# A mixture-of-experts layer: the experts' order made on the chip, and four leftover blocks computed together

**Profile.** The page is one execution under the profiler, slowest core; times in us unless marked ns, Lnnn a source line. Parts: engine busy times, 40 slices in busy tenths (PEclk is TensorE's granted clock), DMA queues, the critical chain, the costliest instruction groups (busy, mean ns, idle before and its releaser), DMA issues.

```text
span 1921.3 us, 30030 instructions
## 1 busy us (share of the span) xinstructions
PE 1851.9 (96%) x9141; PEld 1403.4 (73%) x9142; DVE 1160.7 (60%) x2169; ACT 755.2 (39%) x1391; POOL 238.3 (12%) x337
## 2 busy tenths in 40 slices
PE   5999999999899999999899999999899999999987
PEld 2778777877567777777688888886677777777732
DVE  3788888888620000003555555557678888888748
ACT  3444444444410000013111122222577777777622
POOL 0100000000000000000111110012222222222111
PEclk8999999999899999999999999999999999999989
DMA  9322222222565555546644444337889665789977
GB/s 380 107 82 112 111 88 81 112 111 84 211 249 186 189 188 194 192 155 255 241 144 144 151 153 150 134 131 274 286 307 319 206 205 192 283 286 364 328 300 317
DMA packets 177674, 384.40 MB, mean 200 GB/s; under 512 B 32008, under 2 KB 105880, under 8 KB 170396
## 3 DMA queue, kind: packets, MB, share of 16 engines
q1 hardware_dynamic: 139836, 321.28, 46.2%
q0 software_dynamic: 20608, 53.89, 7.4%
q10 hardware_dynamic: 17184, 8.66, 1.5%
HBM read 298.38 MB, written 105.30 MB: 210 GB/s over the span
## 4 chain that ended last, share of the span: by engine, by line
PE 63%; DMA 3%; DVE 3%; issue 1%; ACT 1%; ACTq 1%; POOL 0%; DVEq 0%; POOLq 0%; SPq 0%
PE bank L165 17%; PE bank L167 17%; PE bank L166 17%; PE bank L2757 4%; PE bank L2722 2%; PE bank L1999 2%; DMA gathered<-h_rows,row_tokens 1%; DMA mixer_parts<-oT_split 1%; ACTq L2318 1%; PE bank L1304 1%; PE bank L2059 1%; PE bank L2818 1%; DVE expert_gate_up L2699 1%; DMA gathered<-weighted_rows 0%; PE bank L2745 0%
## 5 line engine op out<-in xcount | busy, mean ns | idle before, releaser
L2625 DVE TENSOR_TENSOR gate_up_lo<-expert_gate_up,gate_up_hi 128x2048 fp32r<-128x2048 f32 x94 | 214.6, 2287 | 12.2 <-ACT gate_up_hi L2503 11.5
L2503 ACT CAST gate_up_hi<-expert_gate_up 128x2048 fp32r x94 | 180.6, 1924 | 77.3 <-issue 73.6
L1213 DVE SCALAR_TENSOR_TENSOR ma_rows<-tanh_rows,bank 128x512 f32<-128x512 f32 x32 | 20.6, 684 | 310.3 <-PE bank L167 159.9
L165 PE MATMUL bank<-w_mix_hi,hT_hi 128*128 128x512 f32 (+3 forms) x544 | 203.2, 374 | 3.8 <-DVE hT_lo L607 2.5
L166 PE MATMUL bank<-w_mix_hi,hT_lo 128*128 128x512 f32 (+3 forms) x544 | 198.6, 365 | 0.0
L167 PE MATMUL bank<-w_mix_lo,hT_hi 128*128 128x512 f32 (+3 forms) x544 | 198.4, 365 | 0.0
L165 PE MATMUL bank<-gate_up_hi,gathered_T_hi 128*128 128x512 f32 x384 | 154.8, 403 | 4.8 <-DVE gathered_T_lo L2616 2.7
L167 PE MATMUL bank<-gate_up_lo,gathered_T_hi 128*128 128x512 f32 x384 | 150.6, 392 | 0.0
L166 PE MATMUL bank<-gate_up_hi,gathered_T_lo 128*128 128x512 f32 x384 | 150.1, 391 | 0.0
L165 PEld LDWEIGHTS bank<-w_mix_hi,hT_hi 128*128 128x128 f32 (+1 forms) x544 | 100.6, 185 | 36.8 <-issue 20.3
L167 PEld LDWEIGHTS bank<-w_mix_lo,hT_hi 128*128 128x128 f32 (+1 forms) x544 | 100.6, 185 | 19.1
(11 more groups left out here) (416 smaller groups left out, 3933.4 us busy)
## 6 DMA issues: line engine op xcount, KB each, us to landing
expert_gate_up<-in_w_gate SPq DMA_DIRECT2D x33, 1024.0 KB, 7.2
expert_gate_up<-in_w_up SPq DMA_DIRECT2D x33, 1024.0 KB, 9.4
expert_down<-in_w_down SPq DMA_DIRECT2D x32, 1024.0 KB
h_parts<-hT_split SPq DMA_DIRECT2D x16, 1024.0 KB, 5.2
mixer_parts<-oT_split SPq DMA_DIRECT2D x32, 512.0 KB, 8.2
w_ada_part<-in_w_ada SPq DMA_DIRECT2D x16, 1024.0 KB, 10.6
h_parts_b<-hT_split SPq DMA_DIRECT2D x16, 1024.0 KB, 4.8
expert_down<-weighted_rows SPq DMA_DIRECT2D x12, 1024.0 KB, 8.4
```

The source lines that it names most:

```text
L165: nc_mm(out, left[0], right[0], start=first, stop=False)
L1213: last = nc.vector.scalar_tensor_tensor(out=ma[:, par, at], in0=tg[:, at], scalar=1.0, in1=ps[2 + n][:, :], op0=ALU.add, op1=ALU.mult)
L2503: nc.scalar.copy(wg[par][0][:, n * HG:(n + 1) * HG], ring[:, bass.ds(slot * GU + n * HG, HG)]).then_inc(w_hi, 1)
L2625: nc.vector.tensor_tensor(wg[par][1][:, at], ring[:, bass.ds(slot * GU + n * HG, HG)], wg[par][0][:, at].bitcast(F32), ALU.subtract).then_ ...
```

**Starting point.**

| what | us |
|---|---|
| median of 3 runs | 1918.33 |
| lowest and highest | 1917.55, 1921.04 |
| span of the profiled execution | 1921.3 |
| TensorE busy in it | 1851.9 (96%) |
| VectorE, ScalarE, GpSimd busy | 1160.7, 755.2, 238.3 |
| DMA: 384.40 MB, mean over the span | 200 GB/s |

**Task.**

```
def routed_experts(h, idx, wts, w_gate, w_up, w_down):
    ...
    def one_group(args):
        xg, e = args
        return (jax.nn.silu(xg @ w_gate[e]) * (xg @ w_up[e])) @ w_down[e]
    ...
    y_sorted = yb[dest] * wts.reshape(-1)[order][:, None]
    return jax.ops.segment_sum(y_sorted, tok_sorted, num_segments=n)
...
x = x + gate2 * y
...
y_prompt, y_sample = rms_norm(x, normf_g)
```

**Change tried.** The order of the experts is no longer that of their numbers. VectorE looks at how many slots of each expert's last block are filled, leaving out the first four experts, and picks the four with the fewest. These four go to the end of the order; where such a last block holds at most 32 slots, it is taken out of the list. A second list says which expert stands at which place, and where its leftover slots lie in the table; the weight loads follow it. Behind the loop the four leftovers, 32 slots each, are one block: gathered together, turned, and multiplied in full float32 (no split) by the weights that the four last experts left in the ring, each in a column group of 32 of the array. Its result is scattered like any other block's. The rows of x1 lay partly in the ring's slots; now they lie where the split weights were, and are loaded when the last two blocks have gone through gate and up. The closing sums' semaphores are shared with earlier stages.

```diff
...
+        step(nc.vector.tensor_scalar(order, experts_row, float(FIXED), -1.0e6, ALU.is_lt, ALU.mult))
+        step(nc.vector.tensor_tensor(order, order, experts_row, ALU.subtract))
...
+        step(nc.vector.tensor_copy(blocks, ni[:, :]))
+        step(nc.vector.scalar_tensor_tensor(out=left, in0=blocks, scalar=float(-P), in1=n, op0=ALU.mult, op1=ALU.add))
+        step(nc.vector.scalar_tensor_tensor(out=key, in0=left, scalar=float(-NE), in1=order, op0=ALU.mult, op1=ALU.add))
+        step(nc.vector.max(top, key))
+        step(nc.vector.tensor_scalar(work[:, THERE, second], key, top[:, QUAD - 1:QUAD], None, ALU.is_ge))
+        chosen = work[:, THERE, second]
+        step(nc.vector.scalar_tensor_tensor(out=order, in0=left, scalar=float(SLOTS_IN_QUAD - 1), in1=chosen, op0=ALU.is_le, op1=ALU.mult))
+        step(nc.vector.scalar_tensor_tensor(out=n, in0=blocks, scalar=1.0, in1=order, op0=ALU.max, op1=ALU.subtract))
+        step(nc.vector.tensor_tensor(work[:, BLOCKS, second], n, chosen, ALU.mult))
+        step(nc.vector.tensor_tensor(work[:, BLOCKS, first], n, work[:, BLOCKS, second], ALU.subtract))
+        step(nc.vector.tensor_scalar(work[:, THERE, first], chosen, -1.0, 1.0, ALU.mult, ALU.add))
+        step(nc.vector.tensor_tensor_scan(work[:, ENDS, :], work[:, BLOCKS, :], work[:, ZERO, :], 0.0, ALU.add, ALU.add))
...
         ahead["silu"](dve, 1)
         dve.wait_ge(moved, 1)
-        step(nc.vector.tensor_copy(lists[:, :], ps[4][0:1, 0:3 * P]))
+        step(nc.vector.tensor_copy(lists[:, 0:3 * P], ps[4][0:1, 0:3 * P]))
         nc.vector.tensor_scalar(lists[:, 0:P], lists[:, 0:P], RING - 1, None, ALU.bitwise_and).then_inc(ready["lists"], 1)
+        dve.wait_ge(moved, 2)
+        nc.vector.tensor_copy(lists[:, 3 * P:], ps[7][0:1, 0:3 * NE]).then_inc(ready["lists"], 1)
...
+        pe.wait_ge(listed, 2)
+        for k in range(3):
+            last = nc.tensor.matmul(ps[7][0:1, k * NE:(k + 1) * NE], f[:, 6 + k:7 + k], kept["ident"][:, 0:NE], start=True, stop=True)
+        last.then_inc(moved, 1)
...
+    rows = [spare[:, k, :] for k in range(NT)] + [slot(1)[:, 0, :]]
...
+    def by_place(eng, field, place, low, high):
+
+        at = 3 * P + field * NE + place
+        ap = lists[0:1, at:at + 1] if isinstance(at, int) else lists[0:1, bass.ds(at, 1)]
+        return eng.value_load(ap, min_val=low, max_val=high)
...
-            load_gate_up(sp, a, ring, n, slot, w_in[slot])
+            load_gate_up(sp, a, ring, expert_at(n), slot, w_in[slot])
...
-        for n, e in ((0, NE - 4), (1, NE - 2)):
-            wait_apart(sp, w_lo, last_block(e) * 2, passed)
-            for k in range(4):
-                at = 4 * n + k
-                sp.dma_start(x1(at, P), s["x1"][at * P:(at + 1) * P, :]).then_inc(x1_in, 16)
-            if n == 0:
-                wait_apart(sp, w_lo, last_block(NE - 3) * 2, passed)
-                sp.dma_start(gates[0], s["ada"][0:1, GATE2 * D:].to_broadcast([P, D])).then_inc(gates_in, 16)
-                sp.dma_start(gates[1][0:MS, :], s["ada"][1:1 + DEC_B, GATE2 * D:].unsqueeze(1)
-                             .to_broadcast([DEC_B, DEC_T, D])).then_inc(gates_in, 16)
-                sp.dma_start(gates[2], a["normf_g"].unsqueeze(0).to_broadcast([P, D])).then_inc(gates_in, 16)
         fore, total = listed(sp, REST, 0), listed(sp, TOTAL, 0)
-        wait_apart(sp, w_lo, fore * 4 + 8, passed)
-        for at in range(NX, NS):
-            sp.dma_start(x1(at, P), s["x1"][at * P:(at + 1) * P, :]).then_inc(late_in[0], 16)
-        wait_apart(sp, gu, fore * 2 + 4, passed)
-        for at in range(NS, NT + 1):
-            m = P if at < NT else MS
-            sp.dma_start(x1(at, m), s["x1"][at * P:at * P + m, :]).then_inc(late_in[1], 16)
-        wait_apart(sp, stored[0], fore * 16 + 32, passed)
+        for n in range(2):
+            wait_apart(sp, gu, fore * 2 + 3 + n, passed)
+            for at in range(n * NX, (n + 1) * NX):
+                sp.dma_start(x1(at, P), s["x1"][at * P:(at + 1) * P, :]).then_inc(late_in[n], 16)
+        wait_apart(sp, q_tensor, Q_GATE_UP, passed)
+        sp.dma_start(gates[0], s["ada"][0:1, GATE2 * D:].to_broadcast([P, D])).then_inc(gates_in, 16)
+        sp.dma_start(gates[2], a["normf_g"].unsqueeze(0).to_broadcast([P, D])).then_inc(gates_in, 16)
+        sp.dma_start(gates[1][0:MS, :], s["ada"][1:1 + DEC_B, GATE2 * D:].unsqueeze(1)
+                     .to_broadcast([DEC_B, DEC_T, D])).then_inc(gates_in, 16)
+        sp.dma_start(x1(NT, MS), s["x1"][NT * P:NT * P + MS, :]).then_inc(gates_in, 16)
+        wait_apart(sp, stored[0], fore * 16 + 48, passed)
...
+        wait_apart(pool, x_turned, fore * 2 + 3, passed)
+        wait_apart(pool, q_rows_in, 16 * QUAD, passed)
+        pool.indirect_dma_start(out=xg[:, 0, :], out_offset=None, in_=s["h2"],
+                                in_offset=bass.IndirectOffsetOnAxis(ap=quad_rows[:, 0:1].bitcast(U32), axis=0),
+                                bounds_check=TOKENS - 1, oob_is_err=False).then_inc(q_x_in, 16)
         for n, slot in enumerate(LAST):
             scatter(fore * 2 + 2 + n - 1, slot)
+        wait_apart(pool, q_scalar, Q_Y, passed)
+        pool.indirect_dma_start(out=s["y2"], out_offset=bass.IndirectOffsetOnAxis(ap=quad_rows[:, 1:2].bitcast(U32), axis=0),
+                                in_=y[:, 0, :], in_offset=None,
+                                bounds_check=2 * TOKENS - 1, oob_is_err=False).then_inc(stored[0], 16)
...
+        act.wait_ge(ready["lists"], 2)
+        for c in range(QUAD):
+            row = by_place(act, 2, NE - QUAD + c, 0, TABLE - P)
+            act.dma_start(quad_rows[c * (P // QUAD):(c + 1) * (P // QUAD), :], s["table"][bass.ds(row, P // QUAD), :]).then_inc(q_rows_in, 16)
...
         silu(b + 1, 1)
+        act.wait_ge(q_tensor, Q_TURNED)
+        nc.scalar.copy(quad_T[:, 0:4, :], ps[0][:, :].rearrange("p (k m) -> p k m", m=P)).then_inc(q_scalar, 1)
         weigh(b, LAST[1], 16, fore * 16 + 16)
         down_high(b + 1)
         hidden(b + 1, 1)
+        act.wait_ge(q_tensor, Q_GATE_UP)
+        nc.scalar.activation(th[:, :], ps[2][:, 0:EH], ACT.Tanh, scale=0.5).then_inc(q_scalar, 1)
         weigh(b + 1, LAST[2], 16, fore * 16 + 16)
+        act.wait_ge(q_tensor, Q_H_TURNED)
+        nc.scalar.activation(th[:, :], ps[4][:, 0:2 * P], ACT.Copy, scale=0.5).then_inc(q_scalar, 1)
+        act.wait_ge(q_tensor, Q_OUT)
+        act.wait_ge(stored[0], fore * 16 + 32)
+        act.wait_ge(q_rows_in, 16 * QUAD)
+        for n in range(2):
+            last = nc.scalar.activation(y[:, 0, n * 512:(n + 1) * 512], ps[5 + n][:, :], ACT.Copy, scale=quad_rows[:, 2:3].bitcast(F32))
+        last.then_inc(q_scalar, 1)
...
+        dve.wait_ge(q_vector, Q_SILU)
+        nc.vector.tensor_tensor(h[:, :], ps[2][:, EH:2 * EH], th[:, :], ALU.mult).then_inc(q_vector, 1)
...
+        def turn_quad(fore):
+            pe.wait_ge(q_x_in, 16)
+            pe.wait_ge(xT_lo, fore * 2 + 4)
+            for k in range(KD):
+                last = nc.tensor.transpose(ps[k // 4][:, (k % 4) * P:(k % 4 + 1) * P], xg[:, 0, k * P:(k + 1) * P], ident[:, :])
+            last.then_inc(q_tensor, 1)
...
+        def gate_up_quad():
+            pe.wait_ge(q_scalar, Q_T)
+            pe.wait_ge(q_vector, Q_T_REST)
+            pe.wait_ge(w_ready, NE)
+            for k in range(KD):
+                for c in range(QUAD):
+                    at = c * GU + k * 2 * EH
+                    last = nc.tensor.matmul(ps[2][quarter_rows(c), :], quad_T[:, k, quarter_rows(c)], ring[:, at:at + 2 * EH],
+                                            start=(k == 0), stop=(k == KD - 1), tile_position=(0, c * (P // QUAD)))
+            last.then_inc(q_tensor, 1)
...
+        def out_quad(fore):
+            pe.wait_ge(q_scalar, Q_HT)
+            pe.wait_ge(d_ready, NE)
+            pe.wait_ge(y_out, fore * 2 + 4)
+            for n in range(2):
+                for k in range(2):
+                    for c in range(QUAD):
+                        at = c * DOWN + k * D + n * 512
+                        last = nc.tensor.matmul(ps[5 + n][quarter_rows(c), :], th[:, k * P + c * (P // QUAD):k * P + (c + 1) * (P // QUAD)],
+                                                downs[:, at:at + 512], start=(k == 0), stop=(k == 1), tile_position=(0, c * (P // QUAD)))
+            last.then_inc(q_tensor, 1)
...
         step(fore * 2 + 2, 0, fore * 1 + 1)
         gate_up(fore * 2 + 3, 1)
+        turn_quad(fore)
         out(fore * 2 + 2, 0)
         turn_h(fore * 2 + 3, 1)
+        gate_up_quad()
         out(fore * 2 + 3, 1)
+        turn_h_quad(fore)
+        out_quad(fore)
...
```

More of the change, by code:

```diff
@@ L47 @@
 AHEAD = 2
+QUAD = 4
+FIXED = RING
 SEEN = NT - 3
@@ L1364, in gate_b @@
         idf = sb("token_ids_f", [P, 1])
+        with nc.sbuf_tensor("list_work", [P, 12, 2 * NE], F32) as ready["list_work"]:
+            pass
         mods_s = sb("mod_b_sample", [P, 3, Q])
@@ L1390, in gate_b @@
```

(153 more changed lines are left out.)

34 lines of the change are left out of this document (8 added, 26 removed).

**Forecast.** The prediction took TensorE to bound the loop over blocks. Its sum was 1918.3 - 38.3 (blocks) + 8 (joint block) + 7 (lists) + 6 (DMA share and x1 rows) = 1901 us, range 1889 to 1917.

**Effect.** Change in run time: -0.96%.

The kernel with the change took 1901.91 us (median of 4 runs, 1901.54 to 1904.06); the kernel before, on the same chip, 1919.68 us. The ratio is 0.9904, with a 95% interval from 0.9892 to 0.9916: 17.8 us between the medians, about 1% faster. The profiled execution after the change spans 1900.0 us, that of before 1921.3 us.

What follows compares the result with a forecast made beforehand.

Steps and rivals of the forecast that it cites:

- Four blocks at 9.6 us, -38.3 us: Loop over blocks: 48 blocks become 44, each about 9.6 us of TensorE time, so 38.3 us less.
- The joint block, +8 us net: Behind the loop: the four leftovers' joint product takes near 14 us, part falling into TensorE's gap there; net about +8 us.
- The lists, +7 us: Ahead of the loop: some 20 small VectorE steps become nearly 50, perhaps half hidden by TensorE's work, plus ScalarE's reads: +7 us.
- The DMA share and the late rows of x1, +6 us: Late loop and behind: less time for the same expert weights, and all x1 rows arriving behind the loop: +6 us.
- The strongest case for the other side: Late loop: weights limit, half of the 38 us becomes waiting, x1 rows delay closing sums 10 us: about 1922 us; no separate chance.

**Why the prediction was right.**

The prediction was 1901 us, faster; the kernel takes 1901.91 us. The main cause is that the loop over blocks has 44 blocks and not 48, and that each block taken out gives back nearly its full TensorE time: with order, lists and joint block kept but the four blocks put back into the loop, the kernel took 1937.4 us, 35.5 us more.

- **Four blocks at 9.6 us, -38.3 us (38.4 by its own division): right.** In two traces without the change the loop, from its first gathered turn to its last, took 460.5 and 458.3 us, in four with 44 blocks 420.6 to 422.6 us: 37.8 us between the means, 9.4 to 9.5 us a block. That all four last blocks would hold at most 32 slots was argued from the number of experts, and was so.
- **The joint block, +8 us net: right, by 1.5 us.** From the loop's last turn to the last scatter it is 25.2 us before and 31.8 us after, +6.5 us. Gate and up took 7.00 us (7.8 forecast from a similar set of products in the trace before), down 3.69 us (3.9). About half was absorbed, as forecast. What TensorE waited for before, 4.1 us, was the splitting of the last block's down weights into high and low part (1.05 us on ScalarE, then 1.23 us on VectorE), which ScalarE came to only after scaling the result of the block ahead; now the joint block's gate and up run meanwhile. And the last two products in full precision run in 0.86 and 0.87 us, where they took 1.71 and 1.39 us behind that wait, in a stretch whose granted clock was 0.73. The cost depends on four column groups running at once: with one group after the other, gate and up took 22.52 us and the kernel 1917.8 us, which leaves next to nothing of the gain. The Trainium skill ("TensorEngine Tiling (Array Packing)", "Theoretical Speedup") gives up to four times for a dimension of 32. Here it is 22.52 / 7.00 = 3.2 times between the two orders of the same products, within that.
- **The lists, +7 us: right in size, but not in its parts.** Between the last turn of routed rows and the first gathered turn the traces show 31.3 and 31.6 us before, 37.2 to 38.2 us after, about +6 us. The prediction let TensorE's work in between hide half of the growth; it hid next to nothing. VectorE's steps up to the list's fields took 3.9 us before and 8.6 us after; before, the fields were ready 0.5 us ahead of TensorE, so 4.2 us of the growth of 4.7 us became waiting. What makes up the rest was not forecast: the products that move the fields, and the down products behind them, run slower after the wait (the first part of the down products took 5.21 us in the kernel after and 4.29 to 5.21 us in all five traces with the change, 3.65 us in both without; the granted clock from 1350 to 1400 us was 0.93 in the kernel after, 0.97 and 1.00 without the change). 48 further steps in the list made the kernel 8.5 us slower, so no further step is hidden. ScalarE's four reads of the table, which the prediction counted in, do cost something, but behind this stretch: they take ScalarE from 1372.5 to 1375.9 us, and TensorE's wait there for the second block's rows is 2.6 to 3.6 us in the traces with the change, 1.5 and 1.8 us in those without. That lies inside the loop's 37.8 us.
- **The DMA share and the late rows of x1, +6 us: mis-sized.** This was read off a share of 0.93 to 1.01 in the late loop, and a high share is not a wait. After the change it is 1.06 in one stretch, and TensorE is busy in all of it. The four experts stand at the end of the order, and the blocks that the change removes lie behind the last weight load: with the four blocks put back, the DMA share there was only 0.25. The rows of x1 cost about 1 us by the traces, and the kernel that leaves them out was not measurably faster. The closing stretch grew by 1.4 us, of which 0.65 us is the joint block's slower scatter (3.22 us, the former last one 2.57 us).
- **The strongest case for the other side, about 1922 us by weights as the limit, did not come.** It needed half of the 38 us to turn into waiting; with the four blocks put back the loop grew by 37.6 us, nearly their full TensorE time.

So the sum is near partly by chance. The terms that the traces bear out (blocks, joint block, lists, closing stretch) are -37.8 + 6.5 + 6 + 1.4, about -24 us, while the medians differ by 17.8 us: the 6 us put down for the DMA stands in for two things that were not forecast. About 2.6 us lie far ahead of the change: the mixers and the router end at 1323.2 and 1326.1 us in two traces of the kernel before and at 1325.1 to 1328.2 us in five with the change, on the whole later where the granted clock of the first 50 us was lower (0.83 in the two earliest, 0.73 to 0.76 in the four latest); how much of that is scatter was not settled. The other 3.5 us are in the choice of the trace: the two profiled executions differ by 21.3 us. That of after was timed at 1901.75 us for a span of 1900.0 us, as its median; that of before, with a span of 1921.3 us, was by the same difference (an estimate) a run of about 1923 us, above its median of 1919.7 us. Differences between these traces overstate the gain by about that much.

**What to carry to other kernels.**

In a loop that TensorE fills, blocks that are mostly padding cost as much as full ones: take the emptiest remainders out and compute several at once in column groups, with the groups alternating in the instruction order. Put the items whose work shrinks behind the last load, so that the loads keep the time that they had (argued from the DMA share here; another place in the order was not tried). Lists made on the chip are paid in full where the next stage waits for them: count the small dependent steps (0.19 to 0.24 us each here) before adding any. Ten of the list's steps need no counts and still stand on the path, for 2.1 us (1346.15 to 1348.24 us), since VectorE comes to them only when the routing is done; making them earlier was not tried.

**What the runs showed of the hardware that had not been expected.**

The order of the products of several column groups matters, but here only for long rows of one group. 32 products of 512 columns, eight in a row for each group, took 22.52 us, where alternating groups took 7.00 us; 16 such products, two in a row for each group, took 3.73 us, where alternating took 3.69 us. What length between two and eight is still free, and why, was not tried.
